# Sliding-window attention inside a hybrid decoder layer: scores by quarters of the TensorE array, both probability masks on VectorE, scaling on ScalarE

## The chip, the cores and the metric

The kernel runs on one NeuronCore of a Trainium2 chip. The metric is the device time of one execution in microseconds; lower is better. A profiled execution has a span, which is what the trace covers, and a device time of its own, a little longer. The engines are called PE (TensorE; PEld is its weight load), DVE (VectorE), ACT (ScalarE), POOL (GpSimd) and SP (SyncE).

## The reference, cut to what matters

One layer on 512 tokens of width 1024, in fp32. From the normalised input come queries (16 heads of 64), keys and values (4 heads of 64), an SSD branch, and gates. Attention and SSD are gated, added and projected; a gated MLP follows. The attention:

```python
# nb = 4 blocks of 128 queries; each sees its own block and the one before
scores = einsum('bnqhgd,bnshd->bnhgqs', qb, kb) * HEAD_DIM ** -0.5
dist = W + qi - si                                   # W = 128
valid = (dist >= 0) & (dist < WINDOW) & (kpos >= 0)  # exactly 128 keys per query, from block 1 on
m = maximum(where(valid, scores, NEG).max(-1), sink)
p = where(valid, exp(scores - m), 0.0)
probs = p / (p.sum(-1) + exp(sink - m))
out = einsum('bnhgqs,bnshd->bnqhgd', probs, vb)
```

## The kernel before, in words

**The projections carry the kernel.** Every large product is done in a split precision: weights and activations are each a rounded high part and a rest, and three matmuls of 128x128 by 512 (lines 1269 to 1271) make one product. The weights come in 1 MB chunks. ACT rounds a chunk to its high part in two pieces (`split`, L583), DVE subtracts to get the rest (L870), and PE uses them one chunk later. A chunk has two *units* of 24 matmuls each; unit u of a chunk writes PSUM bank u. The chunks follow a fixed list: values and time steps, keys, queries, then four of B and C, xs and z in turn, the attention gates and output, and so on.

**Everything else rides along.** `ATT_STAGES` and `SSD_STAGES` give each small piece of work an engine and a slot within the units (PE has 2 slots per unit, ACT and DVE 3, POOL 1); the pieces are put into each engine's program at those slots by hand, and each engine runs its program in order. Semaphores do the rest. For a conv unit (`bc`, `xs`), ACT evacuates the bank (L786), DVE adds three taps (L1217, reading the same bank; the bank is free after them), ACT takes a tanh (L790), DVE writes the result (L1222). For a z unit, ACT takes the tanh from the bank (L797) and DVE writes `sz` (L1229), which frees the bank.

**Attention** is 16 steps n, one per KV head and block: `att_step(n)` gives head 2*(n//8) + n%2 and block (n%8)//2. A step starts every 1.5 units. So n of 0, 1, 8 and 9 have block 0 and no block before. Even and odd steps share a key tile: the even head lies on partitions 0 to 63, the odd one on 64 to 127. Per step (four query heads at once, 128x512 elements):

- PE `scores` (L1314), for both steps of a pair at once: for each of four heads j and both halves hh of the rows, queries (64x128) as weights, keys of two blocks (256 columns; 128 for block 0) streamed. Step n's scores lie in banks 2 and 3, step n+1's in 4 and 5.
- ACT `own_scores` copies the own block's half to SBUF (L615); DVE `mask_and_max` overwrites those places of it that lie ahead of the query with the scores of the block before (a predicated copy, L945: where the own key is masked, the one of the block before is just valid), takes the maximum (L948) and the small values L950, L952, L953.
- ACT `exponentials` (L621, four, with sums; L624 for the sink). DVE `probabilities`: sums (L958), reciprocal (L960), product (L962).
- PE `probs_t` transposes the four 128x128 tiles into bank 6 (L1323). ACT `probs_t_out` copies bank 6 to `probs_t` (L630). DVE `probs_t_own` multiplies this by `tri` (L968), POOL `probs_t_prev` by `mask_prev_t` (L547): the parts of the own block and the one before.
- PE `values` (L1334), on odd n for the pair; ACT `attended_hi` (L637) and DVE `attended_lo` (L977) split the result in two parts.

The SSD products (L1366) are a later stage: eight matmuls with 64-column weights, which write partitions 0 to 63 and 64 to 127 in turn. `take(b, sem, value)` makes PE wait until bank b's last reader is done. The scaling in `clamp_0` and `clamp_1` (L659) is four ACT operations of 128x128 with a scalar per partition.

Of the kernel before, what the change touches and what calls it, by code (L numbers as in the profile page):

```python
# [17 lines left out]
ALU = mybir.AluOpType  # L18
# [4 lines left out]
P = 128  # L23
# [71 lines left out]
for _p in range(4):  # L95
# [9 lines left out]
SLOTS = {"PE": 2, "ACT": 3, "DVE": 3, "POOL": 1}  # L105
ATT_STAGES = (
    ("PE", "scores", 1), ("PE", "probs_t", 5), ("PE", "values", 7), ("ACT", "own_scores", 1),
    ("ACT", "exponentials", 4), ("ACT", "probs_t_out", 7), ("ACT", "attended_hi", 10),
    ("DVE", "mask_and_max", 1), ("DVE", "probabilities", 4), ("DVE", "probs_t_own", 7),
    ("DVE", "attended_lo", 10), ("POOL", "probs_t_prev", 2))  # L110
SSD_STAGES = (
    ("PE", "x_and_bc", 1), ("PE", "products", 4), ("ACT", "load_decay", -7),
    ("ACT", "load_start_decay", 4), ("ACT", "bc_out", 1), ("ACT", "start_decay", 5),
# [55 lines left out]
def hybrid_layer(nc, x, norm1_w, w_in, b_gate, attn_sinks, w_attn_o, ssd_conv_w, ssd_conv_b, dt_bias,  # L169
# [3 lines left out]
    with ctx:  # L173
        base = 16512

        def sb(name, shape, kb, dt=F32):
            return nc.alloc_sbuf_tensor_at(name, shape, dt, offset=base + int(kb * 1024))
# [34 lines left out]

        S = sb("scores", [P, 2, GQ, P], 128)
        Pr = sb("probs", [P, 2, GQ, P], 132)
        pt = sb("probs_t", [P, GQ, P], 136)
        ptc = sb("probs_t_cur", [P, 2, GQ, P], 138)
        ptp_of = [sb(f"probs_t_prev{i}", [P, GQ, P], o) for i, o in enumerate((142, 203.5))]

# [92 lines left out]
        def sem(name):  # L311
            return ctx.enter_context(nc.semaphore(name))
# [22 lines left out]
        a_sc, a_cur, a_sel, a_max, a_m, a_nm, a_exp, a_es, a_den, a_rd, a_pr = [sem("att_" + s) for s in (  # L335
            "scores", "cur", "selected", "max", "m", "negm", "exp", "sink", "den", "rden", "probs")]
        a_df = sem("att_sinkdiff")
        a_tp, a_pt, a_ptc, a_ptp, a_pv, a_oh, a_ol = [sem("att_" + s) for s in (
            "transposed", "pt", "ptc", "ptp", "pv", "hi", "lo")]
        d_ab = [sem(f"ssd_acs_in{i}") for i in range(3)]  # L340
        d_e2 = sem("ssd_acs2_in")
        (d_x, d_bc, d_bcs, d_cbm, d_seg, d_exp, d_m, d_e2x, d_dd, d_de, d_cd, d_ddt, d_xc, d_xcd, d_dxs, d_stm,
# [151 lines left out]
        def _(eng):  # L494
# [27 lines left out]
            for c, (kind, i) in enumerate(CHUNKS):  # L522
                if kind == "so" and i[1] == 1:
                    if i[0] == 0:
                        eng.wait_ge(c_out, 24)
                    for j in range(2):
                        f = 2 * i[0] + j
                        if i[0] == 0:
                            eng.wait_ge(ao_sp[j], 16 * 4)
                            eng.wait_ge(gs_sp[j], 16 * 4)  # L530
                        else:
                            eng.wait_ge(so_lo, 2 * (i[0] - 1) + j + 1)
                        eng.dma_start(cacc[:, j, :], mixa_d[f]).then_inc(so_in[j], 16)
                        eng.dma_start(cth[:, j, :], gs_d[f]).then_inc(so_in[j], 16)
                for u in range(2):
                    if kind == "ao":
                        eng.wait_ge(ao_out, 2 * i + u + 1)
                        eng.dma_start(mixa_d[2 * i + u], cacc[:, u, :]).then_inc(ao_sp[u], 16)
                    if kind == "gs":
                        eng.wait_ge(gs_tanh, 2 * i + u + 1)  # L540
                        eng.dma_start(gs_d[2 * i + u], cth[:, u, :]).then_inc(gs_sp[u], 16)
                    for n, what in rides_at("POOL", c, u):
                        if what == "probs_t_prev":
                            eng.wait_ge(a_pt, n + 1)
                            if n >= 2:
                                eng.wait_ge(a_pv, n // 2)
                            eng.tensor_tensor(ptp_of[n % 2][:, :, :], pt[:, :, :],  # L547
                                              mprevT[:, :].unsqueeze(1).broadcast_to([P, GQ, P]),
                                              ALU.mult).then_inc(a_ptp, 1)
                        elif what == "mask_cb":  # L550
                            eng.wait_ge(d_bcs, n + 1)
                            eng.tensor_tensor(bncb[:, P:2 * P], bncb[:, P:2 * P], tri[:, :],
                                              ALU.mult).then_inc(d_cbm, 1)
                        elif what == "x_skip_term":
                            g, cc = n // NT, n % NT
                            eng.wait_ge(d_x, n + 1)
                            eng.wait_ge(pcols, 11)
                            v_ = xs[:, TG * g:TG * g + TG, cc * P:(cc + 1) * P]
                            eng.tensor_tensor(v_, v_, dsk[:, TG * g:TG * g + TG].unsqueeze(2)
                                              .broadcast_to([P, TG, P]), ALU.mult).then_inc(d_dxs, 1)  # L560
                        elif what == "sum_tiles":
                            eng.wait_ge(d_sq, n + 1)
                            if n:
                                eng.wait_ge(d_s2, n)
                            eng.tensor_tensor(sq1[:, :], yo[:, 0:2 * P], yo[:, 2 * P:4 * P], ALU.add).then_inc(d_s1, 1)
                            eng.wait_ge(d_s1, n + 1)
                            g, cc = n // NT, n % NT
                            if g:
                                eng.wait_ge(d_sum, g)
                            eng.tensor_tensor(sq2[:, cc, :], sq1[:, 0:P], sq1[:, P:2 * P], ALU.add).then_inc(d_s2, 1)  # L570
# [3 lines left out]
        def _(eng):  # L574
# [26 lines left out]
            def rides(c, u, slot):  # L601
                for n, what in rides_at("ACT", c, u, slot):
# [13 lines left out]
                    elif what == "exponentials":  # L616
# [5 lines left out]
                                         accum_out=rsum[:, n % 2, j:j + 1]).then_inc(a_exp, 1)  # L622
                        eng.wait_ge(a_df, n + 1)
                        A.activation(es[:, n % 2, :], es[:, n % 2, :], ACT.Exp).then_inc(a_es, 1)  # L624
                    elif what == "probs_t_out":
                        eng.wait_ge(a_tp, n + 1)
                        if n:
                            eng.wait_ge(a_ptc, n)
                            eng.wait_ge(a_ptp, n)
                        A.activation(pt[:, :, :], PS[:, 6, :].rearrange("p (j q) -> p j q", j=GQ),  # L630
                                     ACT.Copy).then_inc(a_pt, 1)
                    elif what == "attended_hi":
                        if n % 2 == 0:
                            continue
# [225 lines left out]
        def _(eng):  # L860
# [39 lines left out]
            def rides(c, u, slot):  # L900
                nonlocal n_yo, n_yx, n_stm
                for n, what in rides_at("DVE", c, u, slot):
# [33 lines left out]
                    elif what == "mask_and_max":  # L936
# [14 lines left out]
                        eng.wait_ge(a_m, n + 1)  # L951
                        V.tensor_scalar(nm[:, k, :], m_[:, k, :], -1.0, None, ALU.mult).then_inc(a_nm, 1)  # L952
                        V.tensor_tensor(es[:, k, :], snk_, m_[:, k, :], ALU.subtract).then_inc(a_df, 1)  # L953
                    elif what == "probabilities":
                        k = n % 2
                        eng.wait_ge(a_exp, GQ * (n + 1))
                        eng.wait_ge(a_es, n + 1)
                        V.tensor_tensor(den[:, k, :], rsum[:, k, :], es[:, k, :], ALU.add).then_inc(a_den, 1)  # L958
                        eng.wait_ge(a_den, n + 1)
                        V.reciprocal(rden[:, k, :], den[:, k, :]).then_inc(a_rd, 1)  # L960
                        eng.wait_ge(a_rd, n + 1)
                        V.tensor_tensor(Pr[:, k, :, :], Pr[:, k, :, :], bcast(rden[:, k, :], GQ, P),  # L962
                                        ALU.mult).then_inc(a_pr, 1)
                    elif what == "probs_t_own":
                        eng.wait_ge(a_pt, n + 1)
                        if n >= 2:
                            eng.wait_ge(a_pv, n // 2)
                        V.tensor_tensor(ptc[:, n % 2, :, :], pt[:, :, :], tri[:, :].unsqueeze(1).broadcast_to([P, GQ, P]),  # L968
                                        ALU.mult).then_inc(a_ptc, 1)
                    elif what == "attended_lo":  # L970
                        if n % 2 == 0:
                            continue
# [284 lines left out]
        def _(eng):  # L1257
# [25 lines left out]
            def rides(c, u, slot):  # L1283
                for n, what in rides_at("PE", c, u, slot):
# [17 lines left out]
                    if what == "scores" and n % 2 == 0:  # L1302
                        g, b_ = att_step(n)
                        if n % 8 == 0:
                            eng.wait_ge(qk_ready, 6 + n // 2)
                        for hh in range(2):
                            for q_ in range(2):
                                take(2 + 2 * hh + q_, a_sel, n + hh + 1)
                        k0_ = max(b_ - 1, 0) * P
                        for j in range(GQ):  # L1310
                            c0 = (j % 2) * 2 * P + (0 if b_ else P)
                            for hh in range(2):
                                rows = slice(hh * HD, (hh + 1) * HD)
                                ins = T.matmul(PS[:, 2 + 2 * hh + j // 2, c0:(j % 2 + 1) * 2 * P],  # L1314
                                               qT[rows, (g // 2) * GQ + j, b_ * P:(b_ + 1) * P],
                                               kT[rows, g // 2, k0_:(b_ + 1) * P], start=True, stop=True)
                                if j == GQ - 1:
                                    ins.then_inc(a_sc, 1)
                    if what == "probs_t":
                        eng.wait_ge(a_pr, n + 1)  # L1320
                        take(6, a_pt, n + 1)
                        for j in range(GQ):
                            ins = T.transpose(PS[:, 6, j * P:(j + 1) * P], Pr[:, n % 2, j, :], ident[:, :])  # L1323
                        ins.then_inc(a_tp, 1)
                    if what == "values" and n % 2:
                        g, b_ = att_step(n - 1)
                        eng.wait_ge(a_ptc, n + 1)
                        eng.wait_ge(a_ptp, n + 1)
                        take(7, a_ol, n // 2 + 1)
                        for back in (1, 0) if b_ else (0,):  # L1330
                            for hh in range(2):
# [264 lines left out]
```

## Time and profile before

| what | us |
|---|---|
| median of 3 runs | 1032.49 |
| lowest and highest | 1032.46, 1032.84 |
| the profiled execution, device time | 1032.07 |
| its span | 1030.3 |
| PE busy | 1022.4 |
| DVE busy | 644.9 |
| ACT busy | 466.6 |
| POOL busy | 93.4 |

The busy time of PE is modelled and its matmuls overlap, so a busy PE can still hold small stalls; the starts of consecutive matmuls show them. A matmul in fp32 leaves two records, one in the split precision leaves one. "Idle before, releaser" tells what ended an engine's wait.

### The profile page before, as it was taken

What the parts mean: (1) busy time and instruction counts of PE and PEld (TensorE: products, weight loads), DVE (VectorE), ACT (ScalarE), POOL (GpSimd) and SP (SyncE); (2) the same over time, 40 slices, a digit from 0 to 9 for tenths busy, and PEclk for the clock granted to TensorE, in tenths of its full rate; (3) what the DMA queues carried; (4) which work ended last, traced back from release to release, by engine and by line L of the source; (5) the groups of instructions that cost most, each with busy time, mean ns of one, the idle gap of its engine ahead of it and who ended that gap; (6) DMA issues with size and microseconds to landing.
All of it is one profiled execution on the core that took longest, in us unless ns stands there. A gap on an engine that the chain in (4) does not pass through costs nothing.

```text
span 1030.3 us, 13250 instructions
## 1 busy us (share of the span) xinstructions
PE 1022.4 (99%) x4999; PEld 833.9 (81%) x4999; DVE 644.9 (63%) x897; ACT 466.6 (45%) x834; POOL 93.4 (9%) x128
## 2 busy tenths in 40 slices
PE   9999999999999999999999999999999999999997
PEld 8887777777888888888888888898888888888886
DVE  7638998784476686885754544566766676641332
ACT  6335556454545636765633222444444444331233
POOL 0001111110222120122220100000000000000000
PEclk9999999999999999999999999999999999999999
DMA  7622212224646424445362743223232223232222
GB/s 218 123 85 82 82 52 72 83 82 114 164 113 174 130 85 127 141 123 155 102 212 82 253 156 104 81 82 105 99 120 83 81 84 120 88 130 89 94 71 82
DMA packets 123499, 116.49 MB, mean 113 GB/s; under 512 B 21342, under 2 KB 111782, under 8 KB 123447
## 3 DMA queue, kind: packets, MB, share of 16 engines
q1 hardware_dynamic: 95509, 94.74, 29.9%
q10 hardware_dynamic: 25346, 12.59, 5.3%
q0 software_dynamic: 2592, 8.46, 2.2%
q8 instruction: 34, 0.56, 0.2%
q14 instruction: 18, 0.15, 0.0%
HBM read 109.41 MB, written 6.36 MB: 112 GB/s over the span
## 4 chain that ended last, share of the span: by engine, by line
PE 88%; DVE 9%; ACT 1%; issue 1%; POOL 0%; DVEq 0%; ACTq 0%; POOLq 0%
PE banks L1269 27%; PE banks L1271 26%; PE banks L1270 26%; DVE conv_acc L1217 3%; DVE w_lo L870 2%; PE banks L1366 1%; PE banks L1359 1%; PE banks L1354 1%; PE banks L1314 1%; PE banks L1334 1%; ACT probs L621 1%; PE banks L1342 1%; DVE small L948 1%; DVE scores L945 1%; DVE probs L962 0%
## 5 line engine op out<-in xcount | busy, mean ns | idle before, releaser
L870 DVE TENSOR_TENSOR w_lo<-w_raw,w_hi 128x1024 fp32r<-128x1024 f32 (+1 forms) x166 | 200.1, 1245 | 124.1 <-ACT w_hi L583 122.9
L583 ACT ACTIVATE w_hi<-w_raw 128x1024 fp32r<-128x1024 f32 (+1 forms) x166 | 164.1, 1037 | 108.9 <-PE banks L1271 107.6
L1269 PE MATMUL banks<-xn_hi,w_hi 128*128 128x512 f32 x528 | 212.2, 402 | 0.2 <-DVE sz L1229 0.2
L1270 PE MATMUL banks<-xn_lo,w_hi 128*128 128x512 f32 x528 | 206.2, 391 | 0.0
L1271 PE MATMUL banks<-xn_hi,w_lo 128*128 128x512 f32 x528 | 206.1, 390 | 0.0
L1269 PE MATMUL banks<-hn_hi,w_hi 128*128 128x512 f32 (+1 forms) x376 | 141.3, 376 | 0.0
L1270 PE MATMUL banks<-hn_lo,w_hi 128*128 128x512 f32 (+1 forms) x376 | 141.2, 375 | 0.0
L1271 PE MATMUL banks<-hn_hi,w_lo 128*128 128x512 f32 (+1 forms) x376 | 141.2, 375 | 0.0
L1269 PEld LDWEIGHTS banks<-xn_hi,w_hi 128*128 128x128 f32 x528 | 99.2, 188 | 30.5 <-issue 10.4
L1271 PEld LDWEIGHTS banks<-xn_hi,w_lo 128*128 128x128 f32 x528 | 99.1, 188 | 21.6
L1270 PEld LDWEIGHTS banks<-xn_lo,w_hi 128*128 128x128 f32 x528 | 99.3, 188 | 18.8
L1271 PEld LDWEIGHTS banks<-hn_hi,w_lo 128*128 128x128 f32 x376 | 70.8, 188 | 12.9
L1269 PEld LDWEIGHTS banks<-hn_hi,w_hi 128*128 128x128 f32 x376 | 70.8, 188 | 12.8
L1270 PEld LDWEIGHTS banks<-hn_lo,w_hi 128*128 128x128 f32 x376 | 70.8, 188 | 12.6
L1269 PE MATMUL banks<-w_hi,act_hi 128*128 128x512 f32 x176 | 68.5, 389 | 0.0
L1270 PE MATMUL banks<-w_lo,act_hi 128*128 128x512 f32 x176 | 68.5, 389 | 0.0
L1271 PE MATMUL banks<-w_hi,act_lo 128*128 128x512 f32 x176 | 68.5, 389 | 0.0
L1217 DVE SCALAR_TENSOR_TENSOR conv_acc<-banks,half_conv,conv_acc 128x511 f32<-128x511 f32 (+2 forms) x72 | 53.8, 747 | 5.3 <-ACT conv_acc L786 3.5
L1269 PE MATMUL banks<-y_hi,w_hi 128*128 128x512 f32 x128 | 50.0, 391 | 0.0
L1271 PE MATMUL banks<-y_hi,w_lo 128*128 128x512 f32 x128 | 49.8, 389 | 0.0
L1270 PE MATMUL banks<-y_lo,w_hi 128*128 128x512 f32 x128 | 49.8, 389 | 0.0
L1038 DVE SCALAR_TENSOR_TENSOR conv_acc<-banks,param_cols,conv_acc 128x511 f32<-128x511 f32 (+1 forms) x44 | 32.9, 747 | 23.0 <-ACT conv_acc L707 20.2
(220 smaller groups left out, 1467.5 us busy)
## 6 DMA issues: line engine op xcount, KB each, us to landing
w_raw<-in_w_in SPq DMA_DIRECT2D x29, 1024.0 KB, 5.4
w_raw<-in_w_up SPq DMA_DIRECT2D x22, 1024.0 KB, 5.0
decay<-acs_scratch ACTq DMA_DIRECT2D x16, 512.0 KB, 6.3
w_raw<-in_w_ssd_o SPq DMA_DIRECT2D x8, 1024.0 KB, 5.2
w_raw<-in_w_down SPq DMA_DIRECT2D x8, 1024.0 KB, 5.1
w_raw<-in_w_in SPq DMA_DIRECT2D x16, 256.0 KB, 4.5
w_raw<-in_w_attn_o SPq DMA_DIRECT2D x16, 256.0 KB, 4.9
decay_off<-acs_scratch ACTq DMA_DIRECT2D x32, 128.0 KB, 3.6
```

Source lines behind the costliest of these rows:

```text
L583: A.activation(whi[:, c % 2, lo_:hi_], raw[:, c % 2, lo_:hi_], ACT.Copy).then_inc(w_rounded, 1)
L621: A.activation(Pr[:, n % 2, j, :], S[:, n % 2, j, :], ACT.Exp, bias=nm[:, n % 2, j:j + 1], accum_out=rsum[:, n % 2, j:j + 1]).then_inc(a_e ...
L870: V.tensor_tensor(wlo[:, c % 2, lo_:hi_], raw[:, c % 2, lo_:hi_], f32(whi[:, c % 2, lo_:hi_]), ALU.subtract).then_inc(w_split, 1)
L945: V.copy_predicated(S[:, k, :, :], mprev[:, :].unsqueeze(1).broadcast_to([P, GQ, P]), prev).then_inc(a_sel, 1)
L948: V.tensor_reduce(mx[:, k, :], S[:, k, :, :], AX.X, ALU.max).then_inc(a_max, 1)
L1038: V.scalar_tensor_tensor(out=acc[:, back:SEQ], in0=PS[:, 2 * j + u, 0:SEQ - back], scalar=FW(2 - back, j, 2 * it + u), in1=acc[:, back:SEQ ...
L1217: V.scalar_tensor_tensor(out=acc[:, back:SEQ], in0=b[:, 0:SEQ - back], scalar=CW(3 - back, t), in1=acc[:, back:SEQ], op0=ALU.mult, op1=ALU ...
L1269: T.matmul(out_, w[0], m[0], start=first, stop=False)
L1270: T.matmul(out_, w[0], m[1], start=False, stop=False)
L1271: return T.matmul(out_, w[1], m[0], start=False, stop=last)
L1314: ins = T.matmul(PS[:, 2 + 2 * hh + j // 2, c0:(j % 2 + 1) * 2 * P], qT[rows, (g // 2) * GQ + j, b_ * P:(b_ + 1) * P], kT[rows, g // 2, k0 ...
L1334: ins = T.matmul(PS[rows, 7, :], v[:, b_ - back, (g + hh) * HD:(g + hh + 1) * HD], probs.rearrange("p j q -> p (j q)"), start=back == 1 or ...
```

## The change

It has four parts. From n of 4 on, the scores of a head are no longer one matmul of 128 queries by 256 keys: the queries are taken in two halves of 64, each with its own 192 keys (64 and 128 keys for block 0) and its own 64 PSUM partitions, so each matmul uses a quarter of the array (64 rows by 64 columns). What is left unwritten are scores that the masks drop. The division by the sums moves from one DVE product to four ACT operations, one per query head, at ACT's slot 6. The copy of the transposed probabilities to SBUF goes; DVE reads bank 6 itself and applies both masks, the one of the block before only where there is such a block. POOL has no part in attention any more. Bank 6 is now freed, and the values released, by DVE's own mask.

```diff
@@ ATT_STAGES
-    ("ACT", "exponentials", 4), ("ACT", "probs_t_out", 7), ("ACT", "attended_hi", 10),
-    ("DVE", "mask_and_max", 1), ("DVE", "probabilities", 4), ("DVE", "probs_t_own", 7),
-    ("DVE", "attended_lo", 10), ("POOL", "probs_t_prev", 2))
+    ("ACT", "exponentials", 4), ("ACT", "probabilities", 6), ("ACT", "attended_hi", 10),
+    ("DVE", "mask_and_max", 1), ("DVE", "denominators", 4), ("DVE", "probs_t_masked", 7),
+    ("DVE", "attended_lo", 10))
@@ GpSimd
-                        if what == "probs_t_prev":
-                            eng.wait_ge(a_pt, n + 1)
-                            if n >= 2:
-                                eng.wait_ge(a_pv, n // 2)
-                            eng.tensor_tensor(ptp_of[n % 2][:, :, :], pt[:, :, :],
-                                              mprevT[:, :].unsqueeze(1).broadcast_to([P, GQ, P]),
-                                              ALU.mult).then_inc(a_ptp, 1)
@@ ScalarE
-                    elif what == "probs_t_out":
-                        eng.wait_ge(a_tp, n + 1)
-                        if n:
-                            eng.wait_ge(a_ptc, n)
-                            eng.wait_ge(a_ptp, n)
-                        A.activation(pt[:, :, :], PS[:, 6, :].rearrange("p (j q) -> p j q", j=GQ),
-                                     ACT.Copy).then_inc(a_pt, 1)
+                    elif what == "probabilities":
+                        eng.wait_ge(a_rd, n + 1)
+                        for j in range(GQ):
+                            ins = A.activation(Pr[:, n % 2, j, :], Pr[:, n % 2, j, :], ACT.Identity,
+                                               scale=rden[:, n % 2, j:j + 1])
+                        ins.then_inc(a_pr, 1)
@@ VectorE
-                    elif what == "probabilities":
+                    elif what == "denominators":
...
                         V.reciprocal(rden[:, k, :], den[:, k, :]).then_inc(a_rd, 1)
-                        eng.wait_ge(a_rd, n + 1)
-                        V.tensor_tensor(Pr[:, k, :, :], Pr[:, k, :, :], bcast(rden[:, k, :], GQ, P),
-                                        ALU.mult).then_inc(a_pr, 1)
-                    elif what == "probs_t_own":
-                        eng.wait_ge(a_pt, n + 1)
+                    elif what == "probs_t_masked":
+                        eng.wait_ge(a_tp, n + 1)
                         if n >= 2:
                             eng.wait_ge(a_pv, n // 2)
-                        V.tensor_tensor(ptc[:, n % 2, :, :], pt[:, :, :], tri[:, :].unsqueeze(1).broadcast_to([P, GQ, P]),
-                                        ALU.mult).then_inc(a_ptc, 1)
+                        pt = PS[:, 6, :].rearrange("p (j q) -> p j q", j=GQ)
+                        if att_step(n)[1]:
+                            V.tensor_tensor(ptp_of[n % 2][:, :, :], pt, mprevT[:, :].unsqueeze(1).broadcast_to([P, GQ, P]),
+                                            ALU.mult)
+                        V.tensor_tensor(ptc[:, n % 2, :, :], pt, tri[:, :].unsqueeze(1).broadcast_to([P, GQ, P]),
+                                        ALU.mult).then_inc(a_ptm, 1)
@@ TensorE
                             for hh in range(2):
                                 rows = slice(hh * HD, (hh + 1) * HD)
-                                ins = T.matmul(PS[:, 2 + 2 * hh + j // 2, c0:(j % 2 + 1) * 2 * P],
-                                               qT[rows, (g // 2) * GQ + j, b_ * P:(b_ + 1) * P],
-                                               kT[rows, g // 2, k0_:(b_ + 1) * P], start=True, stop=True)
+                                if n < 4:
+                                    ins = T.matmul(PS[:, 2 + 2 * hh + j // 2, c0:(j % 2 + 1) * 2 * P],
+                                                   qT[rows, (g // 2) * GQ + j, b_ * P:(b_ + 1) * P],
+                                                   kT[rows, g // 2, k0_:(b_ + 1) * P], start=True, stop=True)
+                                for late in range(2) if n >= 4 else ():
+                                    q0_, k2_ = b_ * P + late * HD, max((b_ - 1) * P + late * HD, 0)
+                                    c1 = (j % 2) * 2 * P + P + (late + 1) * HD
+                                    ins = T.matmul(PS[late * HD:(late + 1) * HD, 2 + 2 * hh + j // 2,
+                                                      c1 - (q0_ + HD - k2_):c1],
+                                                   qT[rows, (g // 2) * GQ + j, q0_:q0_ + HD],
+                                                   kT[rows, g // 2, k2_:q0_ + HD], start=True, stop=True)
                                 if j == GQ - 1:
                                     ins.then_inc(a_sc, 1)
                     if what == "probs_t":
                         eng.wait_ge(a_pr, n + 1)
-                        take(6, a_pt, n + 1)
+                        take(6, a_ptm, n + 1)
...
                     if what == "values" and n % 2:
                         g, b_ = att_step(n - 1)
-                        eng.wait_ge(a_ptc, n + 1)
-                        eng.wait_ge(a_ptp, n + 1)
+                        eng.wait_ge(a_ptm, n + 1)
```

## Rows read from the trace of the kernel before

**Rows 1.** The page: busy time by engine; the chain that ended last, by engine.

```profile
PE 1022.4 (99%) x4999; PEld 833.9 (81%) x4999; DVE 644.9 (63%) x897; ACT 466.6 (45%) x834; POOL 93.4 (9%) x128
...
PE 88%; DVE 9%; ACT 1%; issue 1%; POOL 0%; DVEq 0%; ACTq 0%; POOLq 0%
```

**Rows 2.** Stretch us, busy PE, PEld, DVE, ACT, POOL (count), PE clock, DMA share, GB/s.

```profile
104.00:184.00 80.00, 80.00 (x388) 59.86 (x384) 73.01 (x126) 47.45 (x116) 11.60 (x8) 1.00 0.25 76
```

**Rows 3.** The chain of waits from 104 to 184 us, by line.

```profile
by line: DVE conv_acc L1217 24.7%; DVE w_lo L870 17.0%; issue 8.8%; ACT probs L621 7.9%; DVE small L948 7.0%; DVE scores L945 6.8%; DVE probs L962 6.0%; DVE small L950 4.4%; DVE bc L1222 3.0%; DVE a_lo L977 3.0%; DVE probs_t_cur L968 2.3%; 
```

**Rows 4.** PE in order of time at the stall: start, us, engine, line, operation.

```profile
183.87 0.39 PE L1271 MATMUL banks<-xn_hi,w_lo 128*128 128x512 f32 x1
184.43 0.50 PE L1269 MATMUL banks<-xn_hi,w_hi 128*128 128x512 f32 x1 [0.17 <-DVE sz L1229]
```

**Rows 5.** PE: scores of block 3 and block 0, SSD products, cumulated decay.

```profile
187.37 2.00 PE L1314 MATMUL banks<-kT,qT 64*128 64x256 f32 x16
189.30 0.50 PE L1269 MATMUL banks<-xn_hi,w_hi 128*128 128x512 f32 x1
...
145.43 1.16 PE L1314 MATMUL banks<-kT,qT 64*128 64x128 f32 x16
146.53 0.50 PE L1269 MATMUL banks<-xn_hi,w_hi 128*128 128x512 f32 x1
...
267.50 1.09 PE L1366 MATMUL banks<-decay,xdt 128*64 128x128 f32 x16
268.52 0.50 PE L1269 MATMUL banks<-a_hi,w_hi 128*128 128x512 f32 x1
...
58.65 1.06 PE L1291 MATMUL banks<-tri,softplus 128*32 128x128 f32 x8
```

**Rows 6.** Groups by shape, DVE: count | busy us, mean ns | idle before.

```profile
L962 DVE TENSOR_TENSOR probs<-probs,small 128x512 f32<-128x512 f32 x16 | 11.1, 691 | 0.5
L984 DVE TENSOR_TENSOR xdt<-banks,dt 128x512 f32<-128x512 f32 x16 | 10.9, 680 | 2.9 <-PE banks L1342 2.9
L945 DVE COPY_PREDICATED scores<-mask_prev,banks 128x512 f32<-128x512 int32 x12 | 8.8, 736 | 4.1 <-ACT scores L615 4.1
```

**Rows 7.** L950 (min/median/max ns), one case in time, two groups from 104 to 184 us.

```profile
L950 DVE TENSOR_TENSOR small<-small x16: 161/164/1277, 65.9 to 227.1; 128x4 f32<-128x4 f32 x16
...
182.20 1.28 POOL L547 TENSOR_TENSOR probs_t_prev<-probs_t,mask_prev_t 128x512 f32<-128x512 f32 x1 [8.37 <-ACT probs_t L630]
182.23 1.28 DVE L950 TENSOR_TENSOR small<-small 128x4 f32<-128x4 f32 x1
...
L950 DVE TENSOR_TENSOR small<-small 128x4 f32<-128x4 f32 x8 | 3.5, 433 | 0.3
L952 DVE TENSOR_SCALAR small<-small 128x4 f32<-128x4 f32 x8 | 2.4, 300 | 0.3
```

**Rows 8.** Four L659; L621 in the chain; ACT, DVE and PE at step 4.

```profile
415.52 1.27 ACT L659 ACTIVATE decay<-decay,small 128x128 f32<-128x128 f32 x4
...
111.91 1.64 ACT probs L621 x8
...
115.05 0.60 ACT L637 ACTIVATE a_hi<-banks 128x512 fp32r<-128x512 f32 x1 [0.75 <-PE banks L1334]
...
117.58 0.72 DVE L945 COPY_PREDICATED scores<-mask_prev,banks 128x512 f32<-128x512 int32 x1
...
117.61 0.58 PEld L1323 LDWEIGHTS banks<-ident,probs 128*128 128x128 f32 x4
```

**Rows 9.** ACT and PE in order of time at step 10.

```profile
179.02 0.58 ACT L637 ACTIVATE a_hi<-banks 128x512 fp32r<-128x512 f32 x1
...
180.66 0.59 PEld L1323 LDWEIGHTS banks<-ident,probs 128*128 128x128 f32 x4
```

**Rows 10.** DVE's mask and PE's values at step 7.

```profile
154.11 0.68 DVE L968 TENSOR_TENSOR probs_t_cur<-probs_t,tri 128x512 f32<-128x512 f32 x1
...
155.41 0.65 PE L1334 MATMUL banks<-probs_t_prev,v 128*64 128x512 f32 x2
```

More of the change, by code:

```diff
@@ L214, in hybrid_layer @@
         Pr = sb("probs", [P, 2, GQ, P], 132)
-        pt = sb("probs_t", [P, GQ, P], 136)
         ptc = sb("probs_t_cur", [P, 2, GQ, P], 138)
@@ L337, in hybrid_layer @@
         a_df = sem("att_sinkdiff")
-        a_tp, a_pt, a_ptc, a_ptp, a_pv, a_oh, a_ol = [sem("att_" + s) for s in (
-            "transposed", "pt", "ptc", "ptp", "pv", "hi", "lo")]
+        a_tp, a_ptm, a_pv, a_oh, a_ol = [sem("att_" + s) for s in (
+            "transposed", "pt_masked", "pv", "hi", "lo")]
         d_ab = [sem(f"ssd_acs_in{i}") for i in range(3)]
@@ L542, in _ @@
                     for n, what in rides_at("POOL", c, u):
-                        if what == "probs_t_prev":
-                            eng.wait_ge(a_pt, n + 1)
-                            if n >= 2:
-                                eng.wait_ge(a_pv, n // 2)
-                            eng.tensor_tensor(ptp_of[n % 2][:, :, :], pt[:, :, :],
-                                              mprevT[:, :].unsqueeze(1).broadcast_to([P, GQ, P]),
-                                              ALU.mult).then_inc(a_ptp, 1)
-                        elif what == "mask_cb":
+                        if what == "mask_cb":
                             eng.wait_ge(d_bcs, n + 1)
```

## The prediction

> **What bounds the kernel now.** I read the page's busy times first, then its chain of waits. TensorE (PE) is busy 99% of the span, and 88% of the chain that ended last is PE [rows 1]. So time is saved by taking work off PE, or by removing its few stalls; work on another engine counts only where PE ends up waiting for it. The table by stretch shows how near the others are. Most of attention lies between 104 and 184 us, and there DVE is busy 73.0 of 80 us, ACT only 47.5 and POOL 11.6; the granted clock of PE is full [rows 2]. In that stretch the chain of waits is hardly PE's at all: it is DVE operations, with 8% of ACT's exponentials between them [rows 3]. I then measured what this has cost PE. A projection matmul normally starts 0.23 us after the last (24 of them to a unit); from 183.87 to 184.43 the step is 0.56 us, and what ends it is DVE's write of `sz` [rows 4]. Stall: 0.33 us. I found no other step of PE in attention longer than its shape explains. PE bounds, DVE is right behind it at one place.
>
> **Part 1, the scores by quarters (PE).** The scores of two heads' steps are one burst. For block 1 and later it is eight fp32 matmuls, 16 records, 256 columns wide, from 187.37 to the next projection at 189.30: 1.93 us. For block 0, 128 columns wide, it is 145.43 to 146.53: 1.10 us [rows 5]. The difference gives the price of columns, (1.93 - 1.10) / 128 = 6.5 ns per column over the burst. The SSD products are the mirror case: two column halves side by side, 64-column weights, 16 records of 128 columns, 267.50 to 268.52: 1.02 us [rows 5]. That halves do run side by side shows in the cumulated decay, which uses one part of the array: 8 records of 128 columns take 1.06 us there, 16 take 1.09 in the products and 1.16 in the scores of block 0 [rows 5]. The change doubles the records to 32 and makes each 192 columns wide at most. If four quarters run side by side, a burst is a products burst plus 64 columns: 1.02 + 64 x 6.5 ns = 1.44 us. That saves 0.49 us. There are eight bursts; n of 0 and 2 keep the old form; of the six others, n of 8 is block 0, whose later half still needs 128 columns, so it goes only from 1.10 to 1.02. Sum: 5 x 0.49 + 0.08 = 2.5 us. No row shows four quarters at once, so this is bounded: from above by 2.5; from below by taking turns (rival 3). I take the upper end, because rows show both halves of the pattern, each at full overlap, and the new form asks no more of a PSUM partition than the row halves (two streams, different banks) nor more of an SBUF partition than the column halves (two streams).
>
> **Part 2, DVE.** Removed per step: the multiply by the reciprocal sums, 0.69 us. Added, in the 12 of 16 steps that have a block before: a second mask multiply. The operation from PSUM with a broadcast second operand is not there for masks, but `xdt` and `xdt_decayed` are just that, 0.68 us [rows 6]. The predicated copy from PSUM, 0.74 us, is the upper bound [rows 6]; the mask it replaces takes the same 0.68 [rows 10], so reading PSUM instead of SBUF is not counted as a gain. Net over 104 to 184 (multiplies of steps 4 to 10 go, masks of 3 to 9 are doubled where there is a block before, that is five): 7 x 0.69 - 5 x 0.68 = 1.4 us less.
>
> **Part 3, POOL leaves.** Its 16 mask operations, about 1.3 us each, go, and nothing is put in their place. They also delay DVE: L950, four elements per partition and 0.16 us at its least, takes 1.28 us at 182.23, three hundredths of a microsecond after a POOL mask starts, and the two end together [rows 7]. Over 104 to 184 the eight L950 take 3.5 us and the eight L952, operations of the same size, 2.4 us [rows 7]; at 0.16 and 0.17 they would take 1.3 and 1.4: 3.2 us less in DVE's chain.
>
> **Part 4, ACT.** Removed per step: the copy of the transposed probabilities, which costs 0.6 us like the copy L637 of the same size [rows 8]. Added: four scalings of 128x128. Their nearest row is L659, the same shape with a scalar per partition, four in 1.27 us; the upper bound is the four exponentials with the reading of their sums, 1.64 us [rows 8]. ACT has room in total (32 us free in 80), so what counts is place. In even steps ACT must first evacuate the attended values, then scale, and only then copy the next step's own scores. At step 4: a_hi ends at 115.65, scaling then ends at 116.9 (117.3 at the upper bound), and PE wants the probabilities at 117.61 [rows 8]. Slack 0.3 to 0.7 us. This spacing hangs on PE's own units (values, then half a unit), so it returns at every even step. The tightest is step 10, where two weight roundings and the z tanh stand before a_hi: today a_hi ends at 179.60, scaling would end at 180.87, PE wants 180.66 [rows 9]. But the roundings there follow DVE's chain, which is earlier by parts 2 and 3, while PE comes earlier by 1.5 us (three bursts): ACT's chain starts from the same projection, so by my count scaling ends near 179.2 and is wanted at 179.2. Cost taken: 0; at most 0.3. The own scores of odd steps come 1.27 us later than today; at step 5 they would be there at 116.9 + 0.6 = 117.5, and DVE picks them up at 117.58 today [rows 8], so this eats DVE's slack, not PE's.
>
> **Part 5, the waits.** PE's values now wait for both masks from DVE. At step 7 the one mask ends at 154.79 and the values start at 155.41 [rows 10]: the second mask, 0.69, would overrun by 0.1, except that DVE arrives earlier by one multiply and by the POOL delays. Cost 0. DVE also loses the hop over ACT's copy. The stall at 184.43: DVE's relief, 1.4 + 3.2 = 4.6 us, exceeds PE's advance of 1.5 us, but the delayed own scores of step 11 sit in this chain; my count has `sz` ready 0.1 us before it is wanted. Gain 0.33 us. What would be late next is that same `sz`.
>
> **Sum.** 2.5 + 0.33 = 2.8 us. After attention PE is the bound again, so the gain stays. The profiled execution took 1032.07 us outside for a span of 1030.3; the median shown is 1032.49, 0.4 above it. I take the same 2.8 off both: 1029.3 for the one, **1029.7 us** for the median.
>
> **Rivals.**
> 1. *The DVE and ACT ping-pong holds PE* up to 184. Then what PE saves before that is handed back as a longer stall and only the bursts of n of 12 and 14 count: 2 x 0.49 = 1.0 us, 1031.5. For it: DVE busy 91% there, and each exponential and now each scaling sits in its loop. Against it: 4.6 us taken from DVE. 15%.
> 2. *ACT is late with the scaling.* The place is PE's transposes of even steps, and it decides once scaling ends more than the 0.3 to 0.7 us of slack in my count. Something like this can come from scalings as slow as the exponentials, or from the rounding of weights standing in front of them. If each of the seven even steps from 2 on overruns by 0.3 us, 2.1 us are handed back: 1031.8. 8%.
> 3. *Quarters of the same half take turns* (slower). It decides if two quarters on the same rows cannot stream at once when the other rows do too. Then a burst has 16 steps of 192 columns: 1.02 + 0.42 + 8 steps of 0.163 = 2.74 us, 0.81 more than now; n of 8 has 64 and 128 columns in turn, about 1.45, 0.35 more. 5 x 0.81 + 0.35 - 0.33 = +4.1 us, 1036.6. Against it: both halves of the pattern overlap fully. 8%.
> 4. *Records cannot be fed fast enough.* The densest long row of full records I found is the products' 16 in 1.02 us [rows 5]; without 0.15 us of edges, 54 ns each. If that is a floor, 32 records take 1.89 us: the five bursts gain 0.2 in all, n of 8 loses 0.8, the stall gives 0.33: +0.3, 1032.8. 7%. The Trainium skill, "TensorE: Matmul & The Clock Gate", has such a rule, some 62 ns per matmul where the sequencer decodes in software; by its figure a burst would be an estimated 2.0 us, no gain at all. The products at 54 ns already speak against that figure, though not against a floor of their own.
>
> **Numbers.** Forecast 62%; rivals 15, 8, 8, 7%. Over 0.2% is 2.06 us, about what a measurement of this kernel tells from no change. Faster by that: the forecast and a little of rival 2, 0.64. Within: rivals 1, 2 and 4, 0.27. Slower: 0.09. Range: low end 1029.0 (the forecast, with 0.4 for a cheaper burst and the spread of runs and 0.3 more); high end 1032.8, which takes in rivals 1, 2 and 4 and leaves out the third and a little more. The forecast's own range is 1029.0 to 1030.3.
>
> **What would show it.** Bursts of scores with 32 records that last 1.44 us to the next projection (2.7: rival 3; 1.9: rival 4). L950 and L952 never above 0.2 us. The PE step near 183 back at 0.23 us. Transposes starting 0.23 us after the projection before them; where they start later, released by ACT, rival 2. No idle time of PE at the values. I am wrong if PE shows new stalls during attention, or if its burst is not shorter.

## The result and the profile after

The changed kernel took 1034.88 us in the median of 14 runs (1034.37 to 1037.13), the kernel before 1032.47 in 14 runs beside it: a ratio of 1.0024, 95% interval 1.0016 to 1.0031, or 2.4 us **slower**. I had forecast 2.8 us faster, 1029.7, in a range that ended at 1032.8. The profiled execution took 1034.52 us with a span of 1032.8, 2.5 above that of before.

The page of the changed kernel shows less work on PE and DVE and a longer span [rows 1]; in its chain PE has gained, DVE has lost (9 to 6%) and ACT is at 2%:

```profile
PE 1020.5 (99%) x5095; PEld 831.8 (81%) x5095; DVE 632.5 (61%) x893; ACT 476.4 (46%) x882; POOL 69.4 (7%) x112
...
PE 91%; DVE 6%; ACT 2%; issue 1%; POOL 0%; ACTq 0%; DVEq 0%; POOLq 0%
```

The table by stretch has the columns of [rows 2]: stretch, busy time and count for PE, PEld, DVE, ACT and POOL, then PE's clock. From 104 to 184 us DVE is busy 68.3 us where it was 73.0, ACT 52.1 where it was 47.5, POOL has nothing, and PE, which was busy throughout, misses 1.8 us:

```profile
104.00:184.00 80.00, 78.16 (x429) 58.13 (x428) 68.34 (x124) 52.10 (x140) 0.00 (x0) 1.00 0.24 73
```

**The bursts of scores** came out as forecast. This is PE in order of time, at a burst of block 2 and at the one of block 0, each with the projection behind it, as in [rows 5]:

```profile
102.22 1.53 PE L1313 MATMUL banks<-kT,qT 64*64 64x192 f32 x32
103.68 0.50 PE L1261 MATMUL banks<-xn_hi,w_hi 128*128 128x512 f32 x1
...
145.42 1.10 PE L1313 MATMUL banks<-kT,qT 64*64 64x64 f32 x32
146.45 0.50 PE L1261 MATMUL banks<-xn_hi,w_hi 128*128 128x512 f32 x1
```

32 records from 102.22 to 103.68 are 1.46 us (1.44 forecast, 1.93 before), and 145.42 to 146.45 are 1.03 us (1.02 forecast, 1.10 before). Six bursts gave 5 x 0.47 + 0.06 = 2.4 us, where my sum had 2.5.

**DVE** is relieved as forecast too. Groups of DVE from 104 to 184 us, as in [rows 6, 7]: the second mask from PSUM costs 0.68 us, and the two small operations that POOL had delayed are back at 0.16 and 0.17 each, 2.7 us together for 16 where it was 5.9:

```profile
L958 DVE TENSOR_TENSOR probs_t_prev<-banks,mask_prev_t 128x512 f32<-128x512 f32 x5 | 3.4, 680 | 0.0
...
L943 DVE TENSOR_SCALAR small<-small 128x4 f32<-128x4 f32 x8 | 1.4, 170 | 0.3
L941 DVE TENSOR_TENSOR small<-small 128x4 f32<-128x4 f32 x8 | 1.3, 162 | 0.3
```

The stall at `sz` [rows 4] is gone as well. All of this and more is lost in four places, all on PE. They are the first transposes of steps 3, 7, 11 and 15; the bracket is PE's idle time and its releaser:

```profile
107.49 0.33 PE L1323 MATMUL banks<-ident,probs 128*128 128x128 f32 x1 [0.75 <-ACT probs L620]
...
150.59 0.33 PE L1323 MATMUL banks<-ident,probs 128*128 128x128 f32 x1 [1.08 <-ACT probs L620]
...
192.93 0.33 PE L1323 MATMUL banks<-ident,probs 128*128 128x128 f32 x1 [0.75 <-ACT probs L620]
...
235.56 0.33 PE L1323 MATMUL banks<-ident,probs 128*128 128x128 f32 x1 [1.91 <-ACT probs L620]
```

A transpose normally starts 0.23 us after the projection before it. Here it starts after 1.14, 1.47, 1.14 and 2.30 us: 0.9 + 1.2 + 0.9 + 2.1 = 5.1 us late, and each group then takes 0.41 us instead of 0.35, 0.2 more in all. From the first scores to the last values of attention the kernel before takes 176.6 us (62.58 to 239.22), the changed one 179.1 (62.56 to 241.62): +2.4. The account gives -2.4 (bursts) - 0.3 (`sz`) + 5.3 = +2.6.

ACT at step 3 shows why they are late; below it is step 2 for comparison:

```profile
103.78 0.60 ACT L607 ACTIVATE scores<-banks 128x512 f32<-128x512 f32 x1 [0.38 <-PE banks L1313]
104.28 2.00 ACT L575 ACTIVATE w_hi<-w_raw 128x1024 fp32r<-128x1024 f32 x2
106.17 1.26 ACT L620 ACTIVATE probs<-probs,small 128x128 f32<-128x128 f32 x4
...
93.45 0.60 ACT L628 ACTIVATE a_hi<-banks 128x512 fp32r<-128x512 f32 x1 [0.24 <-PE banks L1333]
93.94 1.27 ACT L620 ACTIVATE probs<-probs,small 128x128 f32<-128x128 f32 x4
```

At step 3 the own scores (L607) are copied, then two pieces of the next chunk's weights are rounded (L575, 2.00 us), and only then comes the scaling (L620), 106.17 to 107.43. PE wanted it at about 106.58. At step 2 the scaling follows a_hi (L628) at once. The four scalings take 1.27 us, as L659 had said [rows 8].

### The profile page after: what moved, and what is told of

Same layout as the page of the kernel before. It is cut to its first block, busy times and chain, and to the rows that moved or that the text cites. A ratio compares the mean times of both kernels' runs of the same rounds, so it can differ in the third digit from the quotient of the medians.

```text
span 1032.8 us, 13441 instructions
## 1 busy us (share of the span) xinstructions
PE 1020.5 (99%) x5095; PEld 831.8 (81%) x5095; DVE 632.5 (61%) x893; ACT 476.4 (46%) x882; POOL 69.4 (7%) x112
## 4 chain that ended last, share of the span: by engine, by line
PE 91%; DVE 6%; ACT 2%; issue 1%; POOL 0%; ACTq 0%; DVEq 0%; POOLq 0%
PE banks L1261 28%; PE banks L1263 27%; PE banks L1262 27%; DVE conv_acc L1209 2%; PE banks L1365 1%; PE banks L1358 1%; PE banks L1333 1%; DVE w_lo L861 1%; PE banks L1353 1%; ACT w_hi L575 1%; PE banks L1313 1%; PE banks L1323 1%; PE banks L1341 1%; ACT probs L620 0%; PE banks L1414 0%
## 5 line engine op out<-in xcount | busy, mean ns | idle before, releaser
L575 ACT ACTIVATE w_hi<-w_raw 128x1024 fp32r<-128x1024 f32 (+1 forms) x166 | 164.1, 1037 | 108.9 <-PE banks L1263 107.6
```

The source lines that it names most:

```text
L575: A.activation(whi[:, c % 2, lo_:hi_], raw[:, c % 2, lo_:hi_], ACT.Copy).then_inc(w_rounded, 1)
```

## The experiments

A first theory, A: the quarters work, and the loss is ACT's scaling behind the rounding. Against it stood B (something behind the quarters costs the time), C (ACT is too full in this stage, any place is late) and D (DVE is overloaded). Each run was timed beside the kernel before on the same chip, whose median lay between 1032.3 and 1032.6. "Stretch" is the time on PE from the first scores to the last values.

| run | median us | ratio to before, 95% interval | stretch us |
|---|---|---|---|
| before | 1032.47 | | 176.6 |
| changed | 1034.88 | 1.0024 (1.0016 to 1.0031) | 179.1 |
| quarters alone | 1031.56 | 0.9993 (0.9984 to 1.0002) | 175.8 |
| changed, old scores | 1038.64 | 1.0057 (1.0043 to 1.0071) | 183.0 |
| odd scaling a slot earlier | 1032.79 | 1.0005 (0.9996 to 1.0014) | 176.8 |
| product back on DVE | 1029.69 | 0.9974 (0.9965 to 0.9984) | 174.1 |
| scaling ahead of rounding | 1030.08 | 0.9975 (0.9966 to 0.9985) | 174.0 |
| product on DVE, old scores | 1032.06 | 0.9997 (0.9988 to 1.0006) | 176.4 |
| all quarters, masks ahead of taps | 1033.15 | 1.0006 (0.9997 to 1.0015) | 177.2 |
| product on DVE, all quarters | 1029.05 | 0.9969 (0.9957 to 0.9981) | 173.5 |
| scaling first, all quarters | 1029.48 | 0.9971 (0.9960 to 0.9982) | 173.5 |

**1. The quarters alone**, in the kernel before.

```diff
 (kernel before)
+  for late in range(2) if n >= 4 else (): ...   # the quarter matmuls of the change
```

> The kernel before with the quarter scores alone. Theory A (the loss of the change is ACT's late scaling at steps 3, 7, 11 and 15, and the quarters themselves work): no transposes are late here; six bursts give back 5 x 0.47 + 0.06 = 2.4 us. DVE's chain up to 184 us is as before, so up to 1.5 us of that may come back as a longer stall at z: 1.0 to 2.4 us faster than before. Rival B (what is lost comes with the quarters, by something behind the bursts): no faster than before, or slower.

Measured: 1031.56 us, 0.8 less than before, an interval that just includes no difference; so slightly less than the low end of what A expected, and not slower, as B had it. What PE waited for and for how long (total us, times, longest):

```profile
PE banks L1342 <- DVE probs_t_cur L968: 0.9, 1, 0.9
PE banks L1269 <- DVE sz L1229: 0.8, 1, 0.8
```

The bursts gave 2.4 us, but the values of step 7 now wait for DVE's mask, and the stall at `sz` has grown: by the starts of PE's matmuls 1.0 and 0.95 us late, where before they were 0 and 0.33. 1.6 of 2.4 us came back, all of it from DVE's chain. This is my first rival, real where POOL and DVE still do the masks as before. The trace shows where the late mask of step 7 comes from. These are DVE's two subtractions for the weight rests ahead of it, with POOL's mask beside them; below is the same place in run 4, where POOL has no masks:

```profile
149.15 3.44 DVE L870 TENSOR_TENSOR w_lo<-w_raw,w_hi 128x1024 fp32r<-128x1024 f32 x2
150.04 1.48 POOL L547 TENSOR_TENSOR probs_t_prev<-probs_t,mask_prev_t 128x512 f32<-128x512 f32 x1 [8.00 <-ACT probs_t L630]
...
149.07 2.35 DVE L855 TENSOR_TENSOR w_lo<-w_raw,w_hi 128x1024 fp32r<-128x1024 f32 x2
```

They take 1.09 us longer beside POOL, and the values come 1.0 us late. In the kernel before, POOL's mask at this step took 2.19 us and DVE's two operations their usual time.

**2. The change without the quarters.**

```diff
 (changed kernel)
-  quarter matmuls
+  ins = T.matmul(PS[:, 2 + 2 * hh + j // 2, c0:...], qT[rows, ...], kT[rows, ...])   # 256 columns
```

> The change with the scores in their old form. Theory A: the four late transposes stay (5.4 us together in the changed kernel), the stall at z (0.33 us) goes: 5.0 us slower than before, within 0.5. Rival B: about as fast as before.

Measured: 1038.64 us, 6.3 more than the kernel before beside it. The four late transposes are there, 0.91, 1.19, 0.91 and 2.03 us. That is A, and B falls. The sum is 1.3 us past the 5.0 that I expected, and outside my half microsecond; in the profiled execution PE's clock, told at the end, accounts for 1.6 us, more than the excess.

**3. Scaling of odd steps one slot earlier.**

```diff
 (changed kernel, where the slots are filled)
+        _v -= _w == "probabilities" and _n % 2
```

> The changed kernel, with ACT's scaling of odd steps one slot earlier (5 instead of 6), which puts it ahead of the rounding of the next chunk's weights in the steps where both fall on the start of a chunk. Theory A (the rounding standing in front makes the scaling late): all four late transposes vanish, 5.4 us less than the changed kernel, 2.4 to 2.8 us less than before: 1029.5 to 1030.1 us. Rival C (ACT has too much to do in this stage and any place is late): the stalls move to other steps, and the time stays within 1 us of the changed kernel.

Measured: 1032.79 us: 2.1 less than the changed kernel, and no better than before; neither A (1029.5 to 1030.1) nor C (within 1 us of the changed kernel) had this number. The transposes of steps 3, 7 and 11 are on time, but PE waits elsewhere. ACT, DVE and PE around step 7:

```profile
147.52 1.26 ACT L621 ACTIVATE probs<-probs,small 128x128 f32<-128x128 f32 x4
148.69 0.57 ACT L608 ACTIVATE scores<-banks 128x512 f32<-128x512 f32 x1
...
149.29 0.77 DVE L937 COPY_PREDICATED scores<-mask_prev,neg_tile 128x512 f32<-128x512 int32 x1 [0.95 <-ACT scores L608]
...
157.00 0.65 PE L1334 MATMUL banks<-probs_t_prev,v 128*64 128x512 f32 x2 [1.74 <-DVE probs_t_cur L961]
```

The scaling (L621) now stands ahead of the copy of step 8's own scores (L608), which ends at 149.26; DVE idles 0.95 us before it takes them up (L937). Everything behind it on DVE moves too, the last being the masks, and the values start 1.8 us late. Late by smaller amounts are the values of step 3 (0.2) and the transposes of steps 10 (0.2) and 15 (0.7). This looked like C: place on ACT is scarce, because ACT and DVE hand work to each other in turn. It does not decide between "no place is free" and "this place was wrong too".

**4. The product back on DVE.**

```diff
 (changed kernel)
-    ("ACT", "probabilities", 6)
 VectorE, denominators:
+                        eng.wait_ge(a_rd, n + 1)
+                        V.tensor_tensor(Pr[:, k, :, :], Pr[:, k, :, :], bcast(rden[:, k, :], GQ, P), ALU.mult).then_inc(a_pr, 1)
```

> The changed kernel with the product by the reciprocal sums back on DVE; ACT has no scaling. Theory A: no late transposes. DVE carries both masks and the product, and is 0.2 us worse off by 184 us than in the kernel before (five second masks of 0.68, less 3.2 us that POOL no longer costs it), while PE comes 1.5 us earlier: a stall of up to 2 us at z, so 0.5 to 1.5 us faster than before. Rival C: the same. Rival D (DVE, not ACT, sets the end of this stage): slower than before.

Measured: 1029.69 us, 2.7 less than before, and better than I expected. No transpose is late; DVE, with 0.69 us more per step (busy 74.3 us from 104 to 184, 73.0 in the kernel before), still does not set the end: the one stall in attention is 0.3 us at the values of step 7. D falls. Of the four parts of the change, the one that costs is the scaling on ACT.

**5. Scaling ahead of the rounding.** The steps keep their slot; only where both fall on the start of a chunk does ACT scale first.

```diff
 (changed kernel, ScalarE's loop over the chunks)
+                rides(c, 0, 0, ahead=True)      # only the scaling
                 if 1 < c + 1 < len(CHUNKS) and ...:
                     split(c + 1)
```

> The changed kernel; only in the steps where scaling and the rounding of the next chunk's weights fall on the same start of a chunk (3, 7, 11, 15), the four scalings come before the two roundings; the copy of the next step's own scores stays ahead of both, unlike in the run with the earlier slot. Theory A: the four late transposes vanish (0.9, 1.2, 0.9 and 2.1 us), and DVE is held up less than in that run, so the stall at the values of step 7 is under 1 us: 1029.7 to 1031.0 us. Rival C (no place on ACT is free, each shifts the loss): 1032.5 or more.

Measured: 1030.08 us, 4.8 less than the changed kernel. ACT and PE at step 3, to be held against the fence above:

```profile
104.67 0.60 ACT L611 ACTIVATE scores<-banks 128x512 f32<-128x512 f32 x1 [0.38 <-PE banks L1318]
105.16 1.27 ACT L624 ACTIVATE probs<-probs,small 128x128 f32<-128x128 f32 x4
106.33 1.99 ACT L575 ACTIVATE w_hi<-w_raw 128x1024 fp32r<-128x1024 f32 x2
...
107.23 0.39 PE L1268 MATMUL banks<-xn_hi,w_lo 128*128 128x512 f32 x1
107.46 0.60 PE L1328 MATMUL banks<-ident,probs 128*128 128x128 f32 x4
```

Now own scores (L611), scaling (L624), rounding (L575): the scaling ends at 106.43 and the transposes start at 107.46, 0.23 us behind the projection. In attention nothing is late by more than 0.2 us (transposes of step 15). The whole list of what PE waited for after the first 20 us is this, and it lies behind attention:

```profile
PE banks L1358 <- DVE xdt_decayed L985: 0.3, 1, 0.3
```

ACT does the same work in this run as in the changed kernel, so C falls: the amount was no problem, only the order of two things on one in-order engine.

**6. Masks on DVE, old scores.** As in 4, without the quarters.

> The kernel before with the masks alone on DVE: product on DVE, both masks on DVE from PSUM, no copy by ACT, none of POOL's masks, the scores in their old form. Theory A: this part of the change costs nothing and gains the stall of 0.33 us at z: 1032.0 to 1032.5 us. Rival D (DVE's second masks overload it): slower than before.

Measured: 1032.06 us, 0.5 below the kernel before it ran beside, within the interval of no difference. The stall at `sz` is gone, 0.27 us at the values of step 7 has come. Moving the masks is worth nothing that can be told from the spread by itself. But it is what lets the quarters pay: by medians quarters alone give 0.8 us, masks alone 0.5, both 2.7; by the stretch 0.8, 0.2 and 2.6. It is not that DVE has less to do: from 104 to 184 us it is busy 73.6 us here and 73.0 before. Two things went, POOL's operations beside DVE's and the way over ACT's copy. The first is seen at step 7 (run 1); how the rest divides no run separates.

**7. All bursts by quarters, masks of odd steps ahead of the taps.**

```diff
 (kernel of run 4)
+        _v -= _w == "probs_t_masked" and _n % 2
-                                if n < 4:      # old form
+                                for late in range(2):      # always
```

> Product and both masks on DVE, as in the run with the product back on DVE; besides, the quarter scores in all eight bursts (two more: 0.47 and 0.06 us) and the masks of odd steps one DVE slot earlier, ahead of the taps, since the values of step 7 waited 0.32 us for them. Theory A: 0.8 us less than that run, 1028.9 us, 3.5 us less than before. Rival: the taps, now behind the masks, free their bank late and PE waits there: 1029.7 or more.

Measured: 1033.15 us, 3.5 more than run 4 and 4.2 more than A said. DVE in this run, then in run 4, at the same masks:

```profile
129.82 0.68 DVE L956 TENSOR_TENSOR probs_t_prev<-banks,mask_prev_t 128x512 f32<-128x512 f32 x1
...
131.02 2.30 DVE L1207 SCALAR_TENSOR_TENSOR conv_acc<-banks,half_conv,conv_acc 128x511 f32<-128x511 f32 x3
...
135.72 0.16 DVE L944 TENSOR_TENSOR small<-small 128x4 f32<-128x4 f32 x1 [1.01 <-ACT small L617]
```

```profile
128.87 2.32 DVE L1206 SCALAR_TENSOR_TENSOR conv_acc<-banks,half_conv,conv_acc 128x511 f32<-128x511 f32 x3
131.11 0.68 DVE L955 TENSOR_TENSOR probs_t_prev<-banks,mask_prev_t 128x512 f32<-128x512 f32 x1
...
133.60 0.17 DVE L943 TENSOR_TENSOR small<-small 128x4 f32<-128x4 f32 x1 [0.61 <-ACT small L616]
```

With the masks first (L956 is the first of two), the taps (L1207) end at 133.32 instead of 131.19; ACT's tanh and exponentials wait for the taps, and the sums (L944 here, L943 there) start at 135.72 instead of 133.60. What was meant to spare the values 0.3 us delays the whole exchange by 2 us, and PE waits for the product (the transposes of steps 7, 8, 10 and 15 are 0.5, 0.6, 1.0 and 0.3 us late) and for `sz`:

```profile
PE banks L1321 <- DVE probs L948: 1.6, 3, 0.8
...
PE banks L1259 <- DVE sz L1219: 0.8, 1, 0.8
```

**8 and 9. All bursts by quarters, masks where they were**, with the product on DVE (first) and with the scaling on ACT ahead of the rounding (second).

> Product and both masks on DVE at their old slots, quarter scores in all eight bursts. The run before, which also moved the masks ahead of the taps, came out at 1033.2. If the moved masks were the cause (theory E): two more bursts of 0.06 and 0.47 us, of which up to 0.5 us may come back as a longer wait of the values of step 7 for DVE: 1029.1 to 1029.7. If the quarters of the first two pairs were the cause (rival F): 1031 or more.

> Scaling on ACT ahead of the rounding, as in the run at 1030.08, and quarter scores in all eight bursts. Theory E: 0.5 us less than that run, 1029.5, with less of it handed back than with the product on DVE, since DVE has 0.69 us less per step. Rival F: 1031 or more.

Measured: 1029.05 and 1029.48 us. The cause in run 7 was the moved masks, not the two new bursts (F had 1031 or more). Each stretch is 0.5 us shorter than without these, as the bursts say. Both versions beat both kernels by more than their intervals, the first by 3.4 us against the kernel before; between the two the intervals do not tell.

## Why the prediction was wrong, point by point

- **Part 1, the quarters: right.** 1.46 and 1.03 us for 1.44 and 1.02; 2.4 us for 2.5. Rivals 3 (turns) and 4 (feeding) are out. Without 0.15 us of edges, 32 records in 1.46 us are 41 ns each, so the 54 ns of the products were no floor. The Trainium skill, "TensorE: Matmul & The Clock Gate", section "Wait — 56ns, not 53.3ns?", gives some 62 ns per matmul as the bound with software decoding. Counted by records these bursts are under it; counted by the program's matmuls, which leave two records each, they are at 82 ns (the products at 109). So neither these bursts nor, as I wrote, the products speak against the bound unless each record counts as a matmul, and no run shows how they are decoded.
- **Parts 2 and 3, DVE and POOL: right in size.** The second mask costs 0.68, the small operations lose 3.2 us from 104 to 184, and DVE is busy 4.7 us less there (4.6 forecast). What I had not seen is how much hangs on POOL and the copy going: with them the quarters are worth 0.8 us (run 1), without them 2.4, even with the product on DVE (run 6 against run 4). POOL's masks were also not all about 1.3 us long: their mean was 1.5, the longest 2.19; and I had counted only small operations as delayed, while at step 7 of run 1 it was a large one. The Trainium skill, "GPSIMD Engine Reference", section "Specifications", says that the SBUF interface shared with DVE is contended by DVE operations in a two-port mode or with two SBUF inputs; the 1.28 us of L950, with two, agrees, and after POOL's part was gone its longest is 0.165 us. L952, with one tensor as input, took up to 1.21 us and 0.171 after; whether it ran in a two-port mode no run shows.
- **Part 4, ACT: this is the step that failed.** "What counts is place", I wrote, and then worked out the place for even steps alone: scaling 1.27 us behind a_hi, slack 0.3 to 0.7 us. That holds; no even step is late. Odd steps I did not price at all. Their slot 6 is the first of a unit, in steps 3, 7, 11 and 15 the first of a chunk, and there ACT's program puts `split(c + 1)` ahead of any ride: 2.0 us of rounding. The term was 5.3 us and stood at 0 in my sum. The rows to price it were in the trace of before, at step 3:

```profile
104.76 2.00 ACT L583 ACTIVATE w_hi<-w_raw 128x1024 fp32r<-128x1024 f32 x2
...
107.06 0.60 PE L1323 MATMUL banks<-ident,probs 128*128 128x128 f32 x4
```

  The roundings end at 106.76, and 106.76 + 1.27 is 108.03, 1.0 past what PE wants (0.9 measured); with the earlier burst it stays so, as ACT's copy and PE's transposes both come earlier. Runs 2, 4 and 5 show it from three sides.
- **Rival 2** had the right engine and operation and named the rounding of weights as a cause, but it had the wrong steps, and two fifths of the price (2.1 us for 5.3). At step 15 the delay is 2.1 us, for ACT there is not held by PE but by DVE:

```profile
231.03 0.76 DVE conv_acc L1209
...
231.81 0.64 ACT conv_tanh L781
...
233.20 0.53 ACT w_hi L575 x2
...
234.24 1.27 ACT probs L620 x4
...
235.56 0.66 PE banks L1323 x4
```

  The taps end at 231.78, and tanh, rounding and scaling follow on one another until PE gets its transposes at 235.56. The rounding in this chain is 2 us that PE does not need yet: in run 5 it comes behind the scaling, and PE waits for nothing but 0.2 us here.
- **Rival 1** (DVE and ACT hold PE) did not happen in the changed kernel; it is what run 1 shows.
- **Part 5: right.** The values wait for nothing in the changed kernel, and `sz` is in time.
- **The sum** with the missing term is 1032.5 - 2.8 + 5.3 = 1035.0; measured 1034.9. My range had no room for it, because its bounds for ACT were on durations and on the order at even steps, and none on the order within ACT's queue at odd steps.

## What to carry to other kernels

When a piece of work moves to another in-order engine, write down for every instance, not for a typical one, what stands ahead of it in that engine's program and when its reader wants it; the instances that meet a long routine piece (here two weight roundings at the start of a chunk) are the ones that pay. If they do pay, let the urgent piece pass the patient one before doubting the move: that alone turned 1034.9 into 1030.1 us. And a saving on the bounding engine holds only as far as the second engine's chain has slack: the quarters were worth 0.8 us alone, and 2.4 with POOL's masks and ACT's copy gone from that chain, though DVE was no less busy.

## What the runs showed of the hardware that I had not expected

**Four quarters stream at once, with both records of each fp32 matmul.** A head's four quarter matmuls are issued one behind another, eight records; in the trace the 32 records start in eight groups of four, the four of a group within 0.02 us, the groups 0.16 us apart. Which record is of which quarter the trace does not tell. The burst is even 0.05 us shorter than columns explain: from its first group to the second it is 0.21 us, 0.05 more than between the others, where the old burst with 128-column weights has 0.32 and then 0.22, 0.10 more; the products, with 64-column weights, have 0.16 and then 0.11.

**A wait of PE can also cost its clock.** In run 2 the stall at step 15, 1.87 us idle, is followed by matmuls at wider steps. The stretches and PE in order of time:

```profile
237.00:240.00 3.00, 1.89 (x7) 1.70 (x8) 2.14 (x4) 1.53 (x5) 0.00 (x0) 0.70 0.03 3
240.00:243.00 3.00, 3.00 (x12) 2.34 (x11) 1.08 (x2) 0.00 (x0) 0.00 (x0) 0.73 1.05 249
243.00:246.00 3.00, 3.00 (x15) 2.25 (x15) 0.00 (x0) 0.09 (x1) 0.00 (x0) 1.00 0.49 97
```

```profile
238.11 1.05 PE L1315 MATMUL banks<-ident,probs 128*128 128x128 f32 x4 [1.87 <-ACT probs L620]
...
239.38 0.63 PE L1262 MATMUL banks<-xn_lo,w_hi 128*128 128x512 f32 x1
239.81 0.63 PE L1263 MATMUL banks<-xn_hi,w_lo 128*128 128x512 f32 x1
...
241.52 0.47 PE L1261 MATMUL banks<-xn_hi,w_hi 128*128 128x512 f32 x1
...
242.06 0.40 PE L1263 MATMUL banks<-xn_hi,w_lo 128*128 128x512 f32 x1
242.29 0.39 PE L1261 MATMUL banks<-xn_hi,w_hi 128*128 128x512 f32 x1
```

The granted clock is 0.70 and 0.73 on average in the two stretches around it, so part of them lay at the lower level of 1.2 GHz: the projections start 0.43 us apart from 239.38 to 241.52 and 0.23 apart again from 242.06. From these transposes to the values of step 15 it is 7.70 us here and 6.06 in the changed kernel, so the clock took some 1.6 us on top of the wait. In the changed kernel a like wait, 1.91 us at the same step, was followed by no drop. Each is one profiled execution, and the times of the others suggest that the drop goes with the execution, not with the program: of the changed kernel's fourteen one took 1037.13 us at a mean granted clock of 0.997, the others at most 1035.58 at 0.998 or 0.999; of run 2's five, three took 1038.64 to 1039.29 at 0.997, and two 1036.83 and 1037.84 at 0.998 and 0.999. That these lie at the same stall is not shown. Whoever prices a stall should allow for it.
